# Moving the gate sums, the modulation columns and the router's layout in a three-stage transformer kernel

**Profiler page.** The page is one execution under the profiler, slowest core; times in us unless marked ns, Lnnn a source line. Parts: engine busy times, 40 slices in busy tenths (PEclk is TensorE's granted clock), DMA queues, the critical chain, the costliest instruction groups (busy, mean ns, idle before and its releaser), DMA issues.

```text
span 1894.8 us, 24459 instructions
## 1 busy us (share of the span) xinstructions
PE 1846.8 (97%) x9398; PEld 1525.2 (80%) x9398; DVE 1221.7 (64%) x1319; ACT 943.2 (50%) x1035; POOL 104.2 (5%) x118
## 2 busy tenths in 40 slices
PE   8999999999999999999999999989999989999997
PEld 6888998888888888888888888878888778876764
DVE  5566766566654566655555666787645767868677
ACT  5434535444544464544435443564445446767574
POOL 0100000000000000000100000103100050000000
PEclk8999999999999999999999999999999999999999
DMA  6877465777455556554746776535233357979794
GB/s 231 291 254 245 144 200 177 245 249 245 155 194 187 189 169 203 178 178 146 93 80 190 253 250 215 165 116 173 90 112 134 112 213 239 329 248 339 250 336 185
DMA packets 239273, 379.16 MB, mean 200 GB/s; under 512 B 13511, under 2 KB 149069, under 8 KB 239184
## 3 DMA queue, kind: packets, MB, share of 16 engines
q1 hardware_dynamic: 233728, 365.13, 57.3%
q0 software_dynamic: 5456, 12.81, 4.0%
HBM read 372.83 MB, written 10.30 MB: 202 GB/s over the span
## 4 chain that ended last, share of the span: by engine, by line
PE 91%; DVE 5%; ACT 2%; DMA 1%; issue 1%; SPq 0%; POOLq 0%; ACTq 0%; DVEq 0%
PE ps L373 26%; PE ps L375 26%; PE ps L374 26%; PE ps L1056 2%; PE ps L1078 1%; DVE lo L356 1%; PE ps L2756 1%; PE ps L760 1%; PE ps L1066 1%; ACT hi L350 1%; PE ps L1545 1%; PE ps L1034 1%; DVE late L1913 1%; PE ps L1560 0%; PE ps L487 0%
## 5 line engine op out<-in xcount | busy, mean ns | idle before, releaser
L356 DVE TENSOR_TENSOR lo<-raw,hi 128x2048 fp32r<-128x2048 f32 x296 | 678.1, 2296 | 326.2 <-ACT hi L350 325.0
L350 ACT ACTIVATE hi<-raw 128x2048 fp32r<-128x2048 f32 x296 | 565.2, 1915 | 364.5 <-PE ps L375 355.2
L373 PE MATMUL ps<-hi,xT_hi 128*128 128x512 f32 x1376 | 549.8, 400 | 14.4 <-DVE lo L356 7.9
L375 PE MATMUL ps<-hi,xT_lo 128*128 128x512 f32 x1376 | 538.3, 391 | 0.0
L374 PE MATMUL ps<-lo,xT_hi 128*128 128x512 f32 x1376 | 538.1, 391 | 0.0
L373 PEld LDWEIGHTS ps<-hi,xT_hi 128*128 128x128 f32 x1376 | 259.6, 189 | 69.7 <-issue 9.8
L375 PEld LDWEIGHTS ps<-hi,xT_lo 128*128 128x128 f32 x1376 | 259.4, 189 | 56.0
L374 PEld LDWEIGHTS ps<-lo,xT_hi 128*128 128x128 f32 x1376 | 260.0, 189 | 49.6
L373 PE MATMUL ps<-hi,ffn_hhi 128*128 128x512 f32 x352 | 137.8, 391 | 0.0
L375 PE MATMUL ps<-hi,ffn_hlo 128*128 128x512 f32 x352 | 137.1, 389 | 0.0
L374 PE MATMUL ps<-lo,ffn_hhi 128*128 128x512 f32 x352 | 137.0, 389 | 0.0
(11 more groups left out here) (449 smaller groups left out, 2225.5 us busy)
## 6 DMA issues: line engine op xcount, KB each, us to landing
raw<-in_ffn_w_in SPq DMA_DIRECT2D x176, 512.0 KB, 4.6
raw<-in_ffn_w_out SPq DMA_DIRECT2D x88, 512.0 KB, 4.1
raw<-in_attn_w_qkv SPq DMA_DIRECT2D x72, 512.0 KB, 4.6
raw<-in_w_in SPq DMA_DIRECT2D x64, 512.0 KB, 4.4
modraw<-in_mod_w SPq DMA_DIRECT2D x48, 512.0 KB, 6.5
raw<-in_w_gate SPq DMA_DIRECT2D x48, 512.0 KB, 4.5
raw<-in_w_up SPq DMA_DIRECT2D x48, 512.0 KB, 5.8
raw<-in_w_down SPq DMA_DIRECT2D x48, 512.0 KB, 4.4
```

The source lines that it names most:

```text
L350: nc.scalar.activation(hi[u % SPLIT][:, :], raw[raw_slot(u)][:, :], ACT.Copy).then_inc(S("hi_ready"), 1)
L356: nc.vector.tensor_tensor(lo[u % SPLIT][:, :], raw[raw_slot(u)][:, :], hi[u % SPLIT][:, :].bitcast(F32), ALU.subtract).then_inc(S("lo_read ...
L373: nc.tensor.matmul(dst, w_hi, x_hi, start=start, stop=False, skip_group_check=True)
L375: return nc.tensor.matmul(dst, w_lo, x_hi, start=False, stop=stop, skip_group_check=True)
```

**Starting point.**

| | before |
|---|---|
| median of 3 runs | 1896.77 us (1896.68 to 1901.88) |
| profiled execution: its time, its span | 1896.68 us, 1894.8 us |
| TensorE matmul busy | 1846.8 us, 97% |
| VectorE busy | 1221.7 us, 64% |
| ScalarE busy | 943.2 us, 50% |
| GpSimd busy | 104.2 us, 5% |
| chain that ended last, by engine | PE 91%, DVE 5%, ACT 2%, DMA 1% |

**Reference program.**

```python
def swiglu(h, w_in, w_out):
    gate, up = jnp.split(h @ w_in, 2, axis=-1)
    return (jax.nn.silu(gate) * up) @ w_out

def first_block(x, ...):            # two layers: a short convolution, then attention
    for i in range(2):
        h = h + 0.5 * swiglu(rmsnorm(h, norm_ffn1[i]), ffn1_w_in[i], ffn1_w_out[i])
        h = h + mixer_i(rmsnorm(h, norm_mix[i]))
        h = h + 0.5 * swiglu(rmsnorm(h, norm_ffn2[i]), ffn2_w_in[i], ffn2_w_out[i])
    return h

def second_block(h, c, mod_w, mod_b, ...):
    mod = jax.nn.silu(c) @ mod_w + mod_b                  # 6 vectors of 1024
    shift_m, scale_m, gate_m, shift_f, scale_f, gate_f = jnp.split(mod, 6)
    xm = _rms_norm(h, norm_mix_w) * (1.0 + scale_m) + shift_m
    h = h + gate_m * _hybrid_mixer(xm, w_in, gdn_conv_w, ...)   # projections, causal conv, two recurrences
    xf = _rms_norm(h, norm_ffn_w) * (1.0 + scale_f) + shift_f
    h = h + gate_f * _hierarchical_moe(xf, w_group, w_router, w_gate, w_up, w_down, ...)
    return _rms_norm(h, norm_out_w)

def _hierarchical_moe(xf, ...):     # 4 groups of 4 experts, the best group, its best 2 experts
    group_prob = softmax(xf @ w_group + b_group)
    exp_logits = xf @ w_router + b_router
    ...
```

**Modification.** It has four parts. The 16 modulation columns are all computed behind the transposes that follow the first feed-forward stage; before, 8 were computed ahead of them. The bias of the gates is added on VectorE, ahead of the first two splits of the mixer's weights, where GpSimd added it before; the four gate sums stand behind the first of the mixer's projection units, in banks 4 to 7, with warm-up matmuls where they were and seven more behind the transposes; ScalarE copies the gates two units later, and all units use banks 0 to 3. The split of the experts' second unit stands ahead of the gated add. The router multiplies with tokens as the stationary side, so its result needs no turning and no copy to SBUF.

```diff
--- before.py
+++ after.py
@@ -264,7 +264,6 @@
             raw_extra = sb("raw_extra", [P, UNIT], F32, sc)
             now = sb("now", [P, D], F32, sc)
             strict = sb("strict", [P, P], F32, sc)
-            logits_T = prod[0][0:20, 0:T]
             slot_no = sb("slot_no", [P, T], F32, sc)
             moe_cols = sb("moe_cols", [P, 24], F32, sc)
             rt = sb("rt", [P, 22, 20], F32, sc)
@@ -540,7 +539,7 @@
             return {(3, 0): lambda: turn_tile(pe, n, 0, 0)}
 
 
-        TURN_BANK = {n: 0 if n == 5 else 4 for n in (1, 5, 7, 8)}
+        TURN_BANK = {n: 0 if n in (5, 7) else 4 for n in (1, 5, 7, 8)}
 
         def turn_pe(pe, n, src, ready, counts):
 
@@ -798,19 +797,18 @@
 
         MOD_BANK = (3, 7)
 
-        def mod_cols_pe(pe, n, vecs=(0, 1)):
+        def mod_cols_pe(pe, n):
 
 
             pe.wait_ge(S("mod_free1"), 4 * (n + 1))
             if n:
                 pe.wait_ge(S("h_ready"), 12)
-            for v in vecs:
+            for v in range(2):
                 for k in range(KT):
                     c = v * 256 + (k % 2) * P
                     last = nc.tensor.matmul(ps[:, MOD_BANK[n], v * KT + k:v * KT + k + 1], mod_acc[:, k // 2, c:c + P], ones[:, 0:1],
                                             start=(v == 0 and k == 0), stop=True, skip_group_check=True)
-            if vecs[-1]:
-                last.then_inc(S("mod_turned"), 1)
+            last.then_inc(S("mod_turned"), 1)
 
         def mod_cols_dve(dve, n):
             dve.wait_ge(S("mod_turned"), n + 1)
@@ -835,21 +833,21 @@
 
             pe.wait_ge(S("gate_part"), 4)
             for c in range(4):
-                last = nc.tensor.matmul(ps[:, c, :], ones[:, :], mod_acc3[:, c, :], start=True, stop=True)
+                last = nc.tensor.matmul(ps[:, ACC[c], :], ones[:, :], mod_acc3[:, c, :], start=True, stop=True)
             last.then_inc(S("gate_sum"), 1)
 
-        def gates_pool(pool):
-
-            pool.wait_ge(S("gate_bias"), 32)
-            pool.wait_ge(S("mod_free1"), 12)
+        def gates_dve(dve):
+
+            dve.wait_ge(S("gate_bias"), 32)
+            dve.wait_ge(S("mod_free1"), 12)
             for c in range(4):
                 part = mod_acc3[0:1, c, :].rearrange("p (v n) -> p v n", v=2)
-                nc.gpsimd.tensor_tensor(part, part, modb_row[0:1, :, c * 256:c * 256 + 256], ALU.add).then_inc(S("gate_part"), 1)
+                nc.vector.tensor_tensor(part, part, modb_row[0:1, :, c * 256:c * 256 + 256], ALU.add).then_inc(S("gate_part"), 1)
 
         def gates_act(act):
             act.wait_ge(S("gate_sum"), 1)
             for c in range(4):
-                nc.scalar.activation(gate_row[:, :, c * 256:c * 256 + 256], ps[:, c, :].rearrange("p (v n) -> p v n", v=2),
+                nc.scalar.activation(gate_row[:, :, c * 256:c * 256 + 256], ps[:, ACC[c], :].rearrange("p (v n) -> p v n", v=2),
                                      ACT.Copy).then_inc(S("gate_row"), 1)
 
         def add_gated(dve, last_unit, v, tmp, n, banks=ACC):
@@ -1351,10 +1349,6 @@
         CB2 = 4
         N_HALF = 2 * len(CHUNKS)
 
-        def mix_bank(m):
-
-            return ACC[m] if m < 2 else m % CB2
-
         def mix_u(j):
             return U0["mix"] + 8 + j
 
@@ -1381,11 +1375,11 @@
 
         def mix_proj_pe(pe, n):
             for m in range(8):
-                if m == 2:
-                    pe.wait_ge(S("gate_row"), 4)
                 if m >= CB2:
                     pe.wait_ge(S("gc_copy"), m - CB2 + 1)
-                feat_unit(pe, U0["mix"] + m, mix_bank(m), None if m else n)
+                feat_unit(pe, U0["mix"] + m, m % CB2, None if m else n)
+                if m == 0:
+                    gates_pe(pe)
                 if m == 3:
                     gab_pe(pe)
                 if m == 4:
@@ -1672,7 +1666,7 @@
                 else:
                     act.wait_ge(S("gd_pad"), 2)
                 nc.scalar.activation(xpad[m % 2][:, :, GDN_TAPS - 1:T + GDN_TAPS - 1],
-                                     ps[:, mix_bank(m), :].rearrange("p (f t) -> p f t", f=2), ACT.Copy).then_inc(S("gc_copy"), 1)
+                                     ps[:, m % CB2, :].rearrange("p (f t) -> p f t", f=2), ACT.Copy).then_inc(S("gc_copy"), 1)
 
             def silu(m):
                 act.wait_ge(S("gc_conv"), m + 1)
@@ -1685,6 +1679,7 @@
                 if m >= 1:
                     copy(m - 1)
                 if m == 2:
+                    gates_act(act)
                     act.wait_ge(S("wab_in"), 16)
                     nc.scalar.activation(wab_hi[:, :, :], wab[:, :, :], ACT.Copy).then_inc(S("wab_hi"), 1)
                 if m == 4:
@@ -2500,10 +2495,7 @@
 
             io2 = io4[:, :].rearrange("p (o n) -> p o n", o=1).to_broadcast([P, TT, 4])
             dve.wait_ge(S("rt_mm"), AT["rt_mm"] + 1)
-            nc.vector.tensor_copy(logits_T, ps[0:20, 4, 0:T]).then_inc(S("rt_sb"), 1)
-            split_ahead(dve, u0 + 1, (0,))
-            dve.wait_ge(S("rt_turned"), 1)
-            lg = ps[:, 4, T:T + 40].rearrange("p (t n) -> p t n", t=TT)
+            lg = ps[:, 4, 0:40].rearrange("p (t n) -> p t n", t=TT)
             rb2 = rb[:, :].rearrange("p (o n) -> p o n", o=1)
             then(nc.vector.tensor_tensor(R2("gl", 4), lg[:, :, 0:4], rb2[:, :, 0:4].to_broadcast([P, TT, 4]), ALU.add))
             then(nc.vector.tensor_reduce(R("gm", 1), R2("gl", 4), AX_X, ALU.max))
@@ -2710,15 +2702,11 @@
             pe.wait_ge(S("rw_lo"), 1)
             for k in range(KT):
                 wait_pair(pe, n, k)
-                last = product(ps[0:20, 4, 0:T], rw_hi[:, k, :], rw_lo[:, k, :], xT_hi[:, k, :], xT_lo[:, k, :], k == 0, k == KT - 1)
+                for t in range(TT):
+                    ts = slice(t * P, t * P + P)
+                    last = product(ps[:, 4, t * 20:t * 20 + 20], xT_hi[:, k, ts], xT_lo[:, k, ts], rw_hi[:, k, :], rw_lo[:, k, :],
+                                   k == 0 and t == 0, k == KT - 1)
             last.then_inc(S("rt_mm"), 1)
-
-        def logits_turn_pe(pe):
-
-            pe.wait_ge(S("rt_sb"), 1)
-            for t in range(TT):
-                last = nc.tensor.transpose(ps[:, 4, T + t * 20:T + t * 20 + 20], logits_T[:, t * P:t * P + P], ident[0:20, 0:20])
-            last.then_inc(S("rt_turned"), 1)
 
         def rank_pe(pe):
 
@@ -2783,8 +2771,6 @@
                     for g in range(2):
                         last = product(ps[rows_of(b), gu_bank(b) + g, :], x_hi[:, kk, ss], x_lo[:, kk, ss], w_hi[:, k, g, :], w_lo[:, k, g, :],
                                        kk == 0, kk == KT - 1)
-                    if n == i == j == 0:
-                        logits_turn_pe(pe)
                     if fills and (n == 1 or j in (0, 2)):
                         fill(*fills.pop(0))
                 last.then_inc(S("pair_used"), 1)
@@ -2934,7 +2920,6 @@
             zero_pool(pool)
             router_pool(pool)
             att_pool(pool)
-            gates_pool(pool)
             mix_pool(pool)
             moe_pool(pool)
 
@@ -2966,7 +2951,6 @@
             norm_act(act, 6)
             act.wait_ge(S("mod_scale"), 2)
             turn_act(act, 7, amix[:, 0, :], modcol[:, 0, :])
-            gates_act(act)
             mix_proj_act(act)
             round_ahead(act, U0["moe"])
             norm_act(act, 7)
@@ -3003,12 +2987,13 @@
             add_and_turn_dve(dve, 4, F2.out(N_FFN - 1), 0.5, cols[:, COL["mix"] + KT:COL["mix"] + 2 * KT], U0["att"])
             att_dve(dve, 4)
             ffn_dve(dve, F3, mod_raw3, mod_part3, mod_acc3, 2)
+            gates_dve(dve)
             split_ahead(dve, U0["mix"])
             add_to_h(dve, F3.out(N_FFN - 1), 0.5)
             norm_dve(dve, 6)
             turn_dve(dve, 7)
             mix_proj_dve(dve)
-            split_ahead(dve, U0["moe"], (0,))
+            split_ahead(dve, U0["moe"])
             add_gated(dve, U0["mix_out"] + 3, 0, gv_flat, 0)
             norm_dve(dve, 7)
             router_dve(dve)
@@ -3033,9 +3018,9 @@
             nc.tensor.transpose(ps[:, 2, 0:ROWS_A], rows_a[0:ROWS_A, :], ident[0:ROWS_A, 0:ROWS_A]).then_inc(S("tables_turned"), 1)
             nc.tensor.transpose(ps[:, 3, 0:ROWS_B], rows_b[0:ROWS_B, :], ident[0:ROWS_B, 0:ROWS_B]).then_inc(S("tables_turned"), 1)
 
-            def turn_norm(n, k, then=lambda: warm(BRIDGE_TURN, 3), ahead=lambda: warm(BRIDGE_NORM, 3)):
-
-                ahead()
+            def turn_norm(n, k, then=lambda: warm(BRIDGE_TURN, 3), bridge=BRIDGE_NORM):
+
+                warm(bridge, 3)
                 turn_pe(pe, k, xn, "norm_x", (X_AT[n] + 1, X_AT[n] + 2))
 
                 then()
@@ -3046,13 +3031,13 @@
 
             pe.wait_ge(S("bias_out"), 16)
             pe.wait_ge(S("rows_zeroed"), 64)
-            turn_norm(1, 1, then=lambda: mod_cols_pe(pe, 0, (1,)), ahead=lambda: mod_cols_pe(pe, 0, (0,)))
+            turn_norm(1, 1, then=lambda: mod_cols_pe(pe, 0))
             conv_pe(pe, 1)
             ffn_pe(pe, F1, turn_ahead(pe, 3))
```

(2 more changed lines are left out.)

**Effect.** The kernel now needs 0.65% more time.

The changed kernel takes 1913.32 us, the median of nine runs (1906.52 to 1915.49), beside 1899.56 us for nine runs of the kernel before. The ratio is 1.0065, with a 95% interval of 1.0054 to 1.0077: 12.4 us slower (10.3 to 14.6). The profiled execution took 1908.09 us with a span of 1906.3 us, so its trace shows 11.5 us of the difference. All times, ratios and means leave out the executions in a second, slower state of the chip, which took some 2% longer.

A forecast was written before the change was run, and what follows sets the result against it. TensorE, busy 97% of the span, was taken to set the end through its queue and short waits for VectorE. Terms of +1.8, +4.5 and +2.2 us summed to +8.5 us: 1905.3 us, range 1900.0 to 1910.0.

The forecast's parts named there:

- Columns: After the first feed-forward stage: 16 more column passes behind the transposes take 1.84 us, adding about 1.8 us.
- Gates: After the last feed-forward stage: bias shifts about 2.2 us, exposed gate sums 3.6 us, less time given back; about +4.5 us.
- The gain by warm-up matmuls: Wait after the last feed-forward stage: seven warm-up matmuls bridging it regain part of two microseconds at clock 0.54.
- Router and split: At the router: gated add about 1.6 us later, router matmuls +1 us, some 0.4 us back on VectorE; +2.2 us.
- The other side: Convolution-copy wait at 1245 us absorbs that stage's shift, warm-up holds the clock: 1896.8 us; chances same 0.19, faster 0.06.
- The sum and the base: Whole kernel: the three places sum to +8.5 us, giving 1905.3 us; chance of slower 0.75.

**Why the prediction had the direction right and the size wrong.**

The main cause of the 12.4 us is the router's new layout together with the split ahead of the gated add: these two parts put in alone cost 7.4 us (4.8 to 10.1). Over those runs the time lost to a low clock (time times one minus the mean granted clock) rose by 5.7 us; in their trace the granted clock is 0.5 for about 10 us, from the middle of the router's 48 passes of 20 columns into the experts' first matmuls. With passes of 128 columns and the split left where it was, the router cost 0.6 us (-2.3 to 3.2); the whole change with such passes cost 9.9 us in place of 12.4 us, with intervals that overlap. The gates come second with 3.8 us (1.7 to 5.7), all of it work on TensorE and VectorE that nothing hides. The columns behind the transposes cost 2.1 us (0.2 to 4.2). These sum to 13.3 us, which agrees with the 12.4 us of the whole.

- **Columns: +1.8 us forecast, 2.1 us measured, right in size.** 16 one-column passes moved behind the transposes, onto the path; 16 wide passes there in their place cost 2.5 us. How the 2 us are made up is not settled: by the mean clocks of the runs 1.3 us (standard error 0.6) was low clock, which the forecast did not have, and the rest work. The low clock behind the columns in the trace, a mean of 0.86 over 207 to 219 us, was not brought by the change: in five of six traces in which the code of this place is unchanged the mean is 0.57 to 0.86, and the trace of the kernel before is the one that had none.
- **Gates: +4.5 us forecast, right in size; one term was wrong.** The bias took 2.47 us on VectorE and delayed the residual add by 1.9 us, forecast 2.2 us. The gate sums took 3.59 us behind the first projection unit, in the open, as forecast. The gain by warm-up matmuls, taken from a stretch at 0.54 in the trace of before, was not seen: with the gates' part alone the time lost to a low clock was as in the kernel before (a difference of 0.0 us, standard error 0.8), and that stretch was low in only three of seven traces with the gates as before.
- **Router and split: +2.2 us forecast, 7.4 us measured. This step failed.** It priced 24 more matmuls at their pace at full clock, 2.8 us, less waits and transposes, and put the low clock at and behind them at nothing. The pace was right (0.111 us), and the passes of the changed kernel took 1.5 us longer than those before, as the price less the waits wants it. The clock was not: at and behind the 20-column passes it was 0.5 for 3.4 us in the changed kernel's trace, for 6.8 us with the router's layout alone and for about 10 us with layout and split. With 128 columns in each pass it stayed at 1.0. With the time lost to a low clock taken out, the pair's mean time is 1.7 us above the kernel before, beside the 2.2 us forecast. The split was forecast to delay the gated add by 1.6 us; it did, by 1.5 us, but alone it cost nothing, since VectorE had less to do behind the router. Together with the new router that gain was lost: the pair cost 4 us more than its parts apart, just clear of the noise. In single traces 2.5 us of this show, as a longer low stretch behind the router (1.7 us) and as the split's delay that is not given back (0.8 us); the rest stays open.
- **The other side, a wait of 4.8 us that takes in the shift, did not come.** That wait was 4.82 us before and after: what it waited for moved as far as TensorE did.
- **The sum and the base.** The forecast was +8.5 us, the measured ratio gives +12.4 us (10.3 to 14.6). The forecast time started at 1896.8 us, the median of three runs; nine runs of the same kernel gave 1899.56 us. So 2.8 us of the gap between 1905.3 and 1913.3 us lie in the base; the rest, 5.2 us, is as much as router and split cost above their 2.2 us. The profiled execution that all rows came from was the fastest of those runs.

**What to carry to other kernels.**

A layout that turns few wide passes into many narrow ones has two prices to look for: the passes themselves, and the clock of the work behind them. Here the second was the larger, and making each pass wider with columns that nobody reads took it away. Before a dip of the clock in one trace is put down to a change, it is looked for in other traces of the code without the change: here a dip at the columns that the first trace of the old code lacked was there in five further ones, while the dip behind the router came only with the 20-column passes. Two parts that are free or cheap alone can cost more together, when one uses the slack that the other had.

**What the runs showed of the hardware.**

The granted clock fell to 0.5, which is 1.2 of 2.4 GHz, while TensorE was busy without a gap: in the trace with the router's 20-column layout alone it was busy for 2.00 of 2.00 us in each stretch from 1494 us on, and the clock fell in the stretch from 1496 us. The Trainium skill, page "TensorE: Matmul & The Clock Gate", section "What's actually happening", says that a monitor sets the clock to one of two levels by how busy TensorE has recently been. The two levels agree with these traces (stretches at 1.00 and 0.50, and mixtures at an edge); the profile's busy time, which was full, did not announce the fall, so the granted clock has to be read itself.

The clock also fell ahead of the router, to 0.5 for about 3.4 us, in all four traces in which TensorE waits 2.19 us for the norm there, and in none of the six in which it waits 0.89 us. It cost little: 0.25 us in the trace with the split alone. A wait of 2.04 to 2.06 us ahead of the mixer's projections, in the three traces with the gates moved, brought no such fall.

The same code also drew different dips in different executions: over 207 to 219 us, where the modulation columns are computed, the mean granted clock of six traces with nothing changed at that place was 1.00, 0.86, 0.72 and three times 0.57. The kernel before ranged from 1896.7 to 1902.6 us in nine runs, and differences of 2 us needed a dozen runs to be seen.
